# Order of the residual's last store and of two experts' weight requests in a mixture-of-experts encoder kernel

**Trace summary.** The page is one execution under the profiler, slowest core; times in us unless marked ns, Lnnn a source line. Parts: engine busy times, 40 slices in busy tenths (PEclk is TensorE's granted clock), DMA queues, the critical chain, the costliest instruction groups (busy, mean ns, idle before and its releaser), DMA issues. The chain is left out here.

```text
span 812.6 us, 12300 instructions
## 1 busy us (share of the span) xinstructions
PE 721.4 (89%) x3978; PEld 406.1 (50%) x3979; DVE 321.7 (40%) x900; ACT 214.0 (26%) x575; POOL 201.1 (25%) x478
## 2 busy tenths in 40 slices
PE   6799999999978999999999964999998999999910
PEld 3455544444455666665555543555554555555500
DVE  3853221100088988881555561111121112112138
ACT  2432210111176777771211110111110111111122
POOL 1133332220024230232001223441231434442110
PEclk9999999999999999999999976999998999999965
DMA  8702002000050000000892168899999989999856
GB/s 301 293 1 104 0 1 89 15 0 1 9 204 1 1 1 1 2 2 0 327 419 83 79 225 296 292 343 372 394 341 383 378 293 360 405 370 396 352 219 258
DMA packets 40824, 154.64 MB, mean 190 GB/s; under 512 B 9642, under 2 KB 10794, under 8 KB 31936
## 3 DMA queue, kind: packets, MB, share of 16 engines
q1 hardware_dynamic: 33120, 138.20, 45.3%
q0 software_dynamic: 7648, 15.75, 5.7%
HBM read 142.29 MB, written 20.03 MB: 200 GB/s over the span
## 5 line engine op out<-in xcount | busy, mean ns | idle before, releaser
L1405 PE MATMUL banks<-arena 128*128 128x512 f32 (+1 forms) x384 | 164.5, 582 | 10.2 <-DMA arena<-w_in 7.7
L1670 PE MATMUL banks<-arena 128*64 128x256 f32 x1280 | 155.2, 388 | 5.7 <-issue 2.4
L1670 PEld LDWEIGHTS banks<-arena 128*64 128x64 f32 x1280 | 96.1, 139 | 52.5 <-issue 13.8
L1405 PEld LDWEIGHTS banks<-arena 128*128 128x128 f32 x384 | 72.5, 194 | 86.4 <-issue 79.0
L1679 PE MATMUL banks<-arena 128*64 128x512 f32 x320 | 94.4, 609 | 0.5 <-ACT arena L980 0.5
L1561 PE MATMUL banks<-arena 128*128 128x512 f32 x192 | 86.4, 598 | 1.1 <-DVE arena L1162 1.1
L1326 DVE TENSOR_TENSOR arena<-arena,banks 128x128 f32<-128x128 f32 x40 | 11.5, 288 | 165.4 <-ACT arena L972 165.4
L1118 DVE TENSOR_REDUCE arena<-banks 128x1 f32<-128x512 f32 (+1 forms) x96 | 55.3, 598 | 48.5 <-PE banks L1477 41.5
L903 ACT ACTIVATE arena<-banks,arena 128x512 f32<-128x512 f32 (+1 forms) x96 | 58.2, 611 | 42.6 <-DVE arena L1121 20.6
L1561 PEld LDWEIGHTS banks<-arena 128*128 128x128 f32 x192 | 35.1, 190 | 38.8 <-issue 37.5
L972 ACT ACTIVATE arena<-banks 128x128 f32<-128x128 f32 x40 | 11.1, 277 | 159.0 <-PE banks L1670 159.0
(11 more groups left out here) (179 smaller groups left out, 855.6 us busy)
## 6 DMA issues: line engine op xcount, KB each, us to landing
arena<-w_gate SPq DMA_DIRECT2D x32, 1024.0 KB, 12.7
arena<-w_up SPq DMA_DIRECT2D x32, 1024.0 KB, 12.8
arena<-w_down SPq DMA_DIRECT2D x32, 1024.0 KB, 13.0
arena<-w_in SPq DMA_DIRECT2D x3, 2048.0 KB, 8.3
arena<-pair_rows SPq DMA_DIRECT2D x5, 1024.0 KB, 11.2
arena<-w_out SPq DMA_DIRECT2D x1, 4096.0 KB, 12.8
arena<-xT SPq DMA_DIRECT2D x6, 512.0 KB, 10.2
arena<-x SPq DMA_DIRECT2D x6, 512.0 KB, 10.5
```

Of the source, the lines that this page charges most:

```text
L1405: last = nc.tensor.matmul(bank(mm % 2)[:, 0:GROUP_COLS[g]], xgT[:, t, c, :], w[:, c, :], start=(c == 0), stop=(c == DC - 1))
L1670: last = nc.tensor.matmul(bank(b)[h * SLOTS:(h + 1) * SLOTS, 0:2 * P].rearrange("p (g n) -> p g n", g=2), x_eT[i][:, c, :], w[:, :, c, h * ...
```

**Old kernel.**

| what | value |
|---|---|
| time, median of 3 runs | 811.28 us (810.48 to 814.19) |
| the profiled execution's own time | 814.31 us |
| its span in the trace | 812.6 us |
| TensorE busy | 721.4 us (89%) |
| TensorE weight loads busy | 406.1 us (50%) |
| VectorE busy | 321.7 us (40%) |
| ScalarE busy | 214.0 us (26%) |
| GpSimd busy | 201.1 us (25%) |
| moved by DMA | 154.64 MB, mean 190 GB/s |

**Reference program.**

```python
x = x + jnp.concatenate([a, b], axis=-1) @ w_out[l]
x = x + _hier_moe(_rmsnorm(x, ffn_norm[l]), ...)
return _rmsnorm(x, final_norm)

def _hier_moe(h, ...):
    ...                                   # top-1 group, then top-2 experts in it
    for e in range(N_EXPERTS):            # 32 experts, EXPERT_FF = 256
        y = (jax.nn.silu(t @ w_gate[e]) * (t @ w_up[e])) @ w_down[e]
        out = out + gates[:, e:e + 1] * y
```

**Modification.** The requests for the weights of experts 4 and 5 (the fifth and sixth) now come behind the store of the residual's last tile, and behind a new wait for all the odd `h2` tiles to have landed in memory (the last tile, number 5, among them). No other instruction is changed.

```diff
             for t in range(NT - 1):
                 store_residual(t)
+            store_residual(NT - 1)
             sp.wait_ge(oproj, 2 * NT)
+            sp.wait_ge(h2_stored[(NT - 1) % 2], (NT // 2) * 16)
             load_expert(0, 4)
             load_expert(0, 5)
-            store_residual(NT - 1)
             sp.wait_ge(ids_scattered, 2 * NT * 16)
```

**Estimate beforehand.** It took TensorE's standstill between routing and the first expert as the limit where the change acts. GpSimd's earlier copy (-2.95 us) plus a slower gather (+0.6) gave -2.3 us: 809.0 us, range 805.5 to 813.0.

**Effect.** Slower: a run takes 0.52% more time than it did.

The changed kernel took 818.33 us (median of 6 runs, 815.67 to 820.85) against 813.16 us for the kernel before (median of 6 runs, the three of the section ahead among them). The ratio is 1.0052, with a 95% interval of 1.0028 to 1.0077: slower by about 4.2 us by the ratio, by 5.17 us between the two medians. The profiled execution took 815.67 us with a span of 813.8 us. It reached the store of the last `h2` tile 2.52 us earlier than the profiled execution of before (476.63 against 479.15 us). In the traces of all kernels here that store goes out between 476.63 and 483.04 us, also where nothing ahead of it differs.

The account below looks back on a forecast made before the run.

Parts of the forecast that it names:

- the likeliest case: Whole kernel: 2.3 us gained ahead of the first expert, time within 0.5% of before, chance 0.62.
- the store and the release of GpSimd: Before the first expert: last normalized tile lands near 483 us; GpSimd, released by the id table, copies 2.95 us earlier.
- Two readings on the way: Profile before, 474.5 to 495.5 us: about 7.6 MB moved at 350 to 430 GB/s, nearly all weights of experts four and five.
- the first gather among the weights: From gather issue to TensorE, 6.3 us before: held weights now cover it in full, 0.6 us added for the deeper queue.
- shift as a whole: Expert stage: it starts when expert zero is done, so all of it should move with the -2.3 us.
- The other side: Gather takes 9.3 us, stretched list reload holds VectorE some 4 us in expert zero: about 815.5 us; slower had chance 0.11.
- The delayed weights are needed four experts later and cost nothing: Expert stage: requesting the 6 MB for experts four and five later adds no time.

**Why the prediction was wrong.**

The prediction was 809.0 us, 805.5 to 813.0, the likeliest case a gain of 2.3 us that is lost in the noise. Measured were 818.33 us against 813.16 us, a loss of about 4.2 us (ratio 1.0052, interval 1.0028 to 1.0077). Of the distance to 809.0 us, 1.9 us come from the kernel before, whose median was 811.28 us in its first 3 runs and 813.16 us in all 6; the rest is the gain that did not come and the loss that did.

**The main cause.** The held-back weights of two experts (6 MB) now travelled while the lists of further pairs were reloaded from memory. The reload landed in 7.6 instead of 3.6 us. VectorE, which takes its work in order, waited 3.47 us for it ahead of a copy that TensorE needed, so that TensorE stood 4.61 us in the first expert's turn. The request for the seventh expert's weights waits for that turn to end, and it went out 4.72 us later, counted from the store of the last rows. Where VectorE's work on the lists was only moved behind that copy, with all transfers as in the changed kernel, TensorE's wait fell to 0.50 us and the ratio to 1.0011 (0.9987 to 1.0035), 3.40 us less between the medians. Where the lists alone were made late in the kernel before, with the weights requested early, that request went out 8.15 us later and the kernel lost 9.6 us. So the late lists suffice for a loss, and without them most of this one goes. If the 0.83 us that the same move took off the kernel before are a gain of its own, which its interval leaves open, the lists' part is 2.57 of the 5.17 us between the medians. In the changed kernel the late weights show in no wait of their own: the seventh expert's second weight took 8.3 us from request to landing, 10.3 us before, and TensorE's longest wait for weights was 1.3 us, before 1.4 us.

**Right: the store and the release of GpSimd.** "The store should land near 483 us" and the copy start 2.95 us earlier: the store landed in 3.0 us instead of 9.3 us, and GpSimd's copy came 3.04 us earlier against the store, released by the table of ids as forecast. Two readings on the way, that 7.6 MB moved at 350 to 430 GB/s and that nearly all of them were these weights, were loose and changed nothing: the first of the six slices moved 248 GB/s, and the weights are 6.3 of the 7.6 MB.

**Mis-sized: the first gather among the weights.** It was given 0.6 us more. From its issue to TensorE's transposes it took 7.78 us (484.19 to 491.97 us) instead of 6.29, so 1.5 us more. The gain at TensorE's start was 1.50 us and not 2.3 us.

**The step that failed: what stands between TensorE's start and the end of the first expert.** The sum ended at TensorE's start and let the stage "shift as a whole"; what lies between was put at nothing. In the changed kernel the stage did shift nearly as a whole, but by another amount: 4.72 us later at the seventh expert's request, 3.77 us at the last expert's scatter (298.76 us after the store before, 302.53 us after). The further runs show that it need not (below). The account, after the store of the last rows: TensorE's start -1.50 us; from there to the second expert's matmuls +4.30 us (9.85 us before, 14.15 us after: the wait for the lists was 3.56 us longer, the first expert's own matmuls 0.75 us); those matmuls +1.92 us (5.59 instead of 3.67 us). Together +4.72 us at the seventh expert's request.

The last two terms, 0.75 and 1.92 us, go with the clock. Over the turn of the first expert (from TensorE's start to the seventh expert's request) the stretches view shows, for the kernel before and the changed one:

```profile
495.99:512.49 16.50, 14.53 (x101) 9.21 (x103) 3.73 (x11) 2.47 (x5) 5.13 (x9) 0.81 0.74 234
```

```profile
491.97:514.69 22.72, 17.19 (x102) 10.38 (x103) 3.83 (x11) 2.47 (x5) 5.24 (x11) 0.68 0.93 284
```

The column before the last two is the granted clock: 0.81 of the full 2.4 GHz before, 0.68 after. TensorE came out of routing at the lower of its two levels, 0.50, in both. The 0.75 us fell ahead of the wait for the lists: the first expert's matmuls took 6.54 instead of 5.79 us, and the clock had risen to the full level only at their end. Then TensorE stood still for 4.61 us, and three stretches of the changed kernel, just ahead of this wait, inside it and behind it, show the clock:

```profile
500.00:502.00 2.00, 1.47 (x15) 0.75 (x11) 0.29 (x1) 0.28 (x1) 0.00 (x0) 1.00 1.50 188
```

```profile
504.00:506.00 2.00, 0.00 (x0) 0.00 (x0) 1.37 (x4) 0.00 (x0) 0.00 (x0) 0.50 0.99 414
```

```profile
510.00:512.00 2.00, 2.00 (x21) 1.30 (x18) 0.00 (x0) 0.26 (x1) 1.15 (x2) 0.99 0.48 119
```

It fell back from 1.00 to 0.50 and came up again at about 510 us, so the second expert's matmuls, 3.67 us at full clock, took 5.59 us.

**The other side had been named, and priced too low in chance.** The prediction's strongest way to a slower kernel was a reload of the lists stretched among the weights that holds VectorE about 4 us. That is what happened, with 3.47 us of VectorE's wait. Its loss, 4.2 us (815.5 against 811.28 us), is the measured one, but in part by luck: it had the slower gather eat the whole gain, of which 1.50 us were left, and it had no term for the clock. The prediction gave it part of 0.11. The rows of before said more: with hardly any traffic ahead of it (50 GB/s from 495.5 to 499 us) the reload took 3.6 us and VectorE came to the lists without a wait; the store of 512 KB had shown a factor of three among the same six requests.

**Not shown by the change itself, but by the further runs: late weights are not free.** "The delayed weights are needed four experts later and cost nothing" holds only as long as the DMA engines have an idle stretch ahead of the seventh expert's request to catch up in. The last 5 us ahead of that request, in the kernel before, the changed one, and the changed one with VectorE's work on the lists moved back; the column before the last is the DMA share:

```profile
507.49:512.49 5.00, 5.00 (x40) 2.68 (x38) 1.14 (x3) 0.68 (x2) 2.81 (x5) 1.00 0.62 217
```

```profile
509.69:514.69 5.00, 5.00 (x39) 2.51 (x36) 1.15 (x3) 0.68 (x2) 2.69 (x5) 0.97 0.44 122
```

```profile
505.77:510.77 5.00, 5.00 (x40) 2.68 (x38) 1.79 (x5) 0.68 (x2) 0.00 (x0) 1.00 0.98 378
```

In the changed kernel the DMA engines had caught up and stood half idle, waiting for a request that the lists held up. With the lists out of the way that idle time is gone (0.98), and there the late weights can be felt. With the weights held back still longer, behind the reload of the lists, the gathers took 3.1 us, the seventh expert's request went out 2.37 us sooner than in the kernel before, and the kernel still took 825.47 us, ratio 1.0127: TensorE waited 6.13 and 2.78 us for weights that were on their way (the seventh expert's second weight took 29.1 us to land, against 10.3 before). Later, from 680 to 760 us, the expert stage of the kernel before moves 388 GB/s with a DMA share of 1.02, which leaves little room to make up for what was not moved early (from 640 to 680 us it is 0.92). By that reading, the bytes moved from 10 us ahead of the store to 80 us behind it account for 4.2 us in the changed kernel (1.62 MB short at 388 GB/s), as measured; this is a fit, and no proof of the cause.

The Trainium skill, page "DMA: Bandwidth & Descriptors", section "Queues, rings and completion order", says that each DMA engine takes turns between the queues it has work for, packet by packet. By that rule a small transfer is not shut out by a large one in another queue but shares with it. The traces agree in kind: the gathers, which go out in GpSimd's queue, landed in 2.9 to 3.5 us where no weights moved, and in 7.0 to 8.6 us beside six requests of 1 MB in SyncE's queue, the last of which took 20.4 us.

**What stays open.** With the lists out of the way the changed kernel stood at 1.0011, and the kernel before with the same move at 0.9982 (0.9957 to 1.0007). The difference of 2.45 us between the medians would be the price of the later weights once the lists do not hide it (the bytes moved give 2.3 us), but the intervals overlap. The residual's store put first without the new wait made no difference (ratio 0.999, 0.9967 to 1.0012).

**What to carry to other kernels.**

A transfer that is held back to clear the way for one wait lands on the transfers that follow: list everything that is requested in the window into which it moves, small reloads too, and ask which engine takes them in order ahead of critical work. In a stage where TensorE and the DMA engines are both full, sum the bytes up to the point where the queue is full for good: idle DMA time ahead of that point is lost time, even if the held transfer is not needed for long. Where a small transfer stands in an in-order engine's way, moving its consumer back is the cheaper cure, as it changes no traffic; here it brought the changed kernel back to about the time of the kernel before, not below it.

**What the runs showed of the hardware.**

Among six requests of 1 MB small and large transfers paid about the same: from request to landing a store of 512 KB took 9.3 us against 3.0 us without them, gathers of 64 rows took up to 8.6 us against 2.9 to 3.5 us, and the reload of two lists of 88 KB took 7.6 us against 3.6 us. All of them paid 4.0 to 6.3 us. For the reload it was what stood ahead of it that counted: with nine requests of 1 MB right behind it, in the same queue, it took 3.5 us.

A wait that falls into TensorE's first work after a pause costs more than itself, and here not much by its length: behind waits of 0.50 and 1.05 us the second expert's 32 matmuls took 3.67 us, behind waits of 3.53, 4.61 and 7.45 us they took 5.36, 5.59 and 5.69 us. In the changed kernel these were 1.92 us on top of the 4.61 us, with the granted clock at 0.50 up to about 510 us.
